# Key norms by turned keys and a DMA broadcast, and the front of each head in a new order

### Which function is being tuned?

```python
def l2_normalize(x):
    return x * lax.rsqrt(jnp.sum(x * x, axis=-1, keepdims=True) + RMS_EPS)

def dn_prepare(qkv, b, a, conv_w, a_log, dt_bias):
    qkv = jax.nn.silu(dwconv_centred(qkv, conv_w)).astype(jnp.float32)
    q, k, v = jnp.split(qkv, 3, axis=-1)
    q = l2_normalize(q.reshape(bsz, length, DN_HEADS, DN_HEAD_DIM)) * (DN_HEAD_DIM ** -0.5)
    k = l2_normalize(k.reshape(bsz, length, DN_HEADS, DN_HEAD_DIM))
    ...

def gated_delta_chunked(q, k, v, g, beta, s0):
    ...
    kk = jnp.einsum('nbhid,nbhjd->nbhij', kc, kc)
    a_mat = jnp.where(strict, bc[..., :, None] * kk * decay, 0.0)
    rhs = jnp.concatenate([vc * bc[..., None], kc * (bc * jnp.exp(gc))[..., None]], axis=-1)
    sol = lax.linalg.triangular_solve(a_mat, rhs, left_side=True, lower=True, unit_diagonal=True)
    ...
    def step(s, xs):
        u_i, w_i, qg_i, qk_i, kd_i, gl_i = xs
        v_new = u_i - jnp.einsum('bhcd,bhde->bhce', w_i, s)
        o_i = jnp.einsum('bhcd,bhde->bhce', qg_i, s) + jnp.einsum('bhij,bhje->bhie', qk_i, v_new)
        s = s * gl_i[..., None, None] + jnp.einsum('bhcd,bhce->bhde', kd_i, v_new)
        return s, o_i
```

### What does the change do?

The squares are no longer summed by TensorE. TensorE turns the raw keys (after SiLU) into bank 7 between the state steps, ScalarE squares and sums each turned chunk, takes the root, VectorE inverts, TensorE turns the 11 columns of 1/norm, ScalarE copies them out, a DMA stores them to DRAM and two DMAs load them back broadcast to all partitions. VectorE multiplies the keys by them out of SBUF, in four operations after the last of the chain. At the front, key-key products are first and no longer wait for the turned keys to be read; identity copies into `x_half` and `y_half` go from VectorE to GpSimd; the reading of turned keys, the query-key products' decay and the output gate go into levels 0 to 2 of the inverse; the projection's pieces, the convolutions, the values and the copies are put in other levels. For the first head the same steps stand ahead of the loop over heads.

```diff
+PREPARE_PM = GROUP_PM // 2
+LEVEL_SLOTS = 3 * 6
+EVAC_LEVEL = {1: 0, 3: 1, 5: 2}
 CHAIN_FILL = [8] * 4 + [3] * LAT + [7, 6, 6]
 NPIECE = len(PIECES)
 CONV_K = [(0, p, t) for p in range(NPIECE) for t in range(TAPS)]
 CONV_V = [(1, p, t) for p in range(NPIECE) for t in range(TAPS)]
-CONV_LEVEL = {2: CONV_K[0:5], 4: CONV_K[5:8], 5: CONV_K[8:10], 6: CONV_K[10:12]}
-CONV_REST = {0: CONV_V[10:13], 1: CONV_V[13:15]}
+CONV_LEVEL = {3: CONV_K[0:3], 4: CONV_K[3:5], 5: CONV_K[5:8], 6: CONV_K[8:10]}
+K_LEFT = 10
+CONV_REST = {1: CONV_V[10:12], 2: CONV_V[12:15]}
 CONV_FIRST = {lv: CONV_V[5 * lv:5 * lv + 5] for lv in range(3)}
 ROW_ORDER = [1, 2, 3, 0]
-KR = [list(range(0, 4)), list(range(4, C_A + 1)), [C_C0, C_C1, C_B]]
-NKN = 5
-KN_DONE = [1, 3, 5]
+KX = (NCK - 1) * P + 2
+NKN = 4
...
-        sq = nc.alloc_sbuf_tensor_at("k_squares", [P, CV], F32, offset=pad_at)
+        sq = nc.alloc_sbuf_tensor_at("k_squares", [P, 4, P], F32, offset=pad_at)
+        kx = nc.alloc_sbuf_tensor_at("key_rows", [P, KX], F32, offset=pad_at)
+        kx_dram = nc.dram_tensor("key_rows_dram", (1, NCK * P), F32).ap()
+        k_rt = nc.alloc_sbuf_tensor_at("k_rstd_turned", [NCK, P], F32, offset=core.w_ba_at)
...
+        KK_BANK, KT_BANK = (0, 1, 4), (2, 3, 5)
...
-        def pe_sums(pe, h):
-            pe.wait_ge(sqd, (h + 1) * NPIECE)
-            for c in range(NCK):
-                mm = pe.matmul(bank[7][:, c:c + 1], chunk(sq, c), mats[:, C_ONE, 0:1], start=True, stop=True)
-            mm.then_inc(ssd, 1)
-        def pe_key_rows(pe, h, kb):
+        def pe_turn_raw_keys(pe, h, kb):
+            a, b = KB[kb]
+            pe.wait_ge(silk, (h + 1) * NPIECE)
+            if kb:
+                pe.wait_ge(sqd, h * 3 + kb)
+            for c in range(a, b):
+                mm = pe.transpose(bank[7][:, (c - a) * P:(c - a + 1) * P], chunk(k_n[h % 2], c), mats[:, C_ID, :])
+            mm.then_inc(ktr, 1)
+        def pe_turn_key_scales(pe, h):
             pe.wait_ge(rcd, h + 1)
-            if kb:
-                pe.wait_ge(knd, h * NKN + KN_DONE[kb - 1])
-            for n, c in enumerate(KR[kb]):
-                mm = pe.matmul(bank[7][:, n * P:(n + 1) * P], k_stat[:, 1, c:c + 1].broadcast_to([P, P]), mats[:, C_ID, :], start=True, stop=True)
-            mm.then_inc(krd, 1)
+            pe.transpose(bank[7][0:NCK, 0:P], k_stat[:, 1, :], mats[:, C_ID, :]).then_inc(krt, 1)
...
-            def fill(slot):
-                if h + 1 < HEADS:
-                    pe_proj(pe, h + 1, slot * GROUP_PM // 4, (slot + 1) * GROUP_PM // 4)
             pe.wait_ge(knd, (h + 1) * NKN)
             if h:
                 pe.wait_ge(oad, h * 4)
+            pe.wait_ge(evac, (h + 1) * 6)
             for kb, (a, b) in enumerate(KB):
                 for c in range(a, b):
-                    mm = pe.transpose(bank[kb][:, (c - a) * P:(c - a + 1) * P], chunk(kn, c), mats[:, C_ID, :])
+                    mm = pe.matmul(bank[KK_BANK[kb]][:, (c - a) * P:(c - a + 1) * P], chunk(kn, c), chunk(kn, c), start=True, stop=True)
+                mm.then_inc(kkd, 1)
+            for kb, (a, b) in enumerate(KB):
+                for c in range(a, b):
+                    mm = pe.transpose(bank[KT_BANK[kb]][:, (c - a) * P:(c - a + 1) * P], chunk(kn, c), mats[:, C_ID, :])
                 mm.then_inc(ktd, 1)
-            fill(0)
-            fill(1)
-            for kb, (a, b) in enumerate(KB):
-                pe.wait_ge(kdd, h * 5 + TOK_DONE[kb])
-                for c in range(a, b):
-                    mm = pe.matmul(bank[kb][:, (c - a) * P:(c - a + 1) * P], chunk(kn, c), chunk(kn, c), start=True, stop=True)
-                mm.then_inc(kkd, 1)
-            fill(2)
             for n, u in enumerate((U_AF, U_BF, U_AB, U_BB)):
                 k, q = chunk(kn, CHUNK_OF[u]), core.q_dn[:, h, (n % 2) * 2:(n % 2) * 2 + P]
-                mm = pe.matmul(bank[3][:, n * P:(n + 1) * P], *((k, q) if n < 2 else (q, k)), start=True, stop=True)
+                mm = pe.matmul(bank[6][:, n * P:(n + 1) * P], *((k, q) if n < 2 else (q, k)), start=True, stop=True)
             mm.then_inc(qkq, 1)
-            if h:
-                pe.wait_ge(evac, (h + 1) * 6)
-                pe_turn_o(pe, h - 1)
-            fill(3)
+            if h + 1 < HEADS:
+                pe_proj(pe, h + 1, 0, PREPARE_PM)
...
+                if lv == 1:
+                    pe.wait_ge(kdd, h * 5 + TOK_DONE[q])
...
+                    at = lambda n: PREPARE_PM + n * (HALF_PM - PREPARE_PM) // LEVEL_SLOTS
...
+                if lv == 1 and h:
+                    pe.wait_ge(qkm, h + 1)
+                    pe_turn_o(pe, h - 1)
+                if lv == 2:
...
+                if fill and u in (1, 3, 5):
+                    pe_turn_raw_keys(pe, h + 1, u // 2)
             from_state(2)
-            if fill:
-                pe_sums(pe, h + 1)
             solve(2)
             filler(4 + LAT)
+            if fill:
+                pe_turn_key_scales(pe, h + 1)
             to_state(2)
-            if fill:
-                pe_key_rows(pe, h + 1, 0)
             from_state(3)
             filler(5 + LAT)
-            if fill:
-                pe_key_rows(pe, h + 1, 1)
             solve(3)
             filler(6 + LAT)
-            if fill:
-                pe_key_rows(pe, h + 1, 2)
...
-        def act_square_k(act, h):
-            act.wait_ge(cvk, (h + 1) * len(CONV_K))
-            for p, (a, b) in enumerate(PIECES):
-                act.wait_ge(silk, h * NPIECE + p + 1)
-                act.activation(sq[:, a:b], k_n[h % 2][:, a:b], ACT.Square).then_inc(sqd, 1)
+        def act_square_k(act, h, kb):
+            a, b = KB[kb]
+            act.wait_ge(ktr, h * 3 + kb + 1)
+            for c in range(a, b):
+                ins = act.activation(sq[:, c - a, :], bank[7][:, (c - a) * P:(c - a + 1) * P], ACT.Square, accum_out=k_stat[:, 0, c:c + 1])
+            ins.then_inc(sqd, 1)
...
-            act.wait_ge(ssd, h + 1)
-            act.activation(k_stat[:, 0, :], bank[7][:, 0:NCK], ACT.Sqrt, bias=core.eps[:, 0:1]).then_inc(rsd, 1)
+            act.wait_ge(sqd, (h + 1) * 3)
+            act.activation(k_stat[:, 0, :], k_stat[:, 0, :], ACT.Sqrt, bias=core.eps[:, 0:1]).then_inc(rsd, 1)
+        def act_key_scales(act, h):
+            act.wait_ge(krt, h + 1)
+            if h:
+                act.wait_ge(krs, 16 * h)
+            act.activation(k_rt[:, :], bank[7][0:NCK, 0:P], ACT.Copy).then_inc(krc, 1)
...
-            if h + 1 < HEADS:
-                act_evacuate(act, h + 1, 0)
...
+                act_silu_k(act, h + 1)
                 act_evacuate(act, h + 1, 3)
-                act_silu_k(act, h + 1)
-                act_square_k(act, h + 1)
+                for kb in range(3):
+                    act_square_k(act, h + 1, kb)
+                act_root_k(act, h + 1)
                 act_evacuate(act, h + 1, 4)
-                act_root_k(act, h + 1)
             solved(2)
+            if fill:
+                act_key_scales(act, h + 1)
...
-        def dve_norm(dve, h, bank_no):
+        def dve_norm(dve, h):
             kn = k_n[h % 2]
             blocks = lambda b0, b1: kn[:, b0 * BW:b1 * BW].rearrange("p (b w) -> p b w", w=BW)[:, :, 0:P]
-            ctx0 = CHUNK_AT[C_C0]
-            parts = [(0, blocks(0, 4), quad(7, 4)), (1, blocks(4, LAT), quad(7, LAT - 4)), (1, chunk(kn, C_A), bank[7][:, 3 * P:4 * P]),
-                     (2, kn[:, CHUNK_AT[C_B] + P - 2:CHUNK_AT[C_B] + P], bank[7][:, 3 * P - 2:3 * P]), (2, kn[:, ctx0:ctx0 + CTX], bank[7][:, 0:2 * P])]
-            for kb, keys, scales in parts:
-                if kb == bank_no:
-                    dve.wait_ge(krd, h * 3 + kb + 1)
-                    dve.tensor_tensor(keys, keys, scales, ALU.mult).then_inc(knd, 1)
+            scales = lambda b0, b1: kx[:, b0 * P:b1 * P].rearrange("p (b w) -> p b w", w=P)
+            ctx0, last = CHUNK_AT[C_C0], CHUNK_AT[C_B] + P - 2
+            dve.wait_ge(kri, 32 * (h + 1))
+            for keys, factor in ((blocks(0, 4), scales(0, 4)), (blocks(4, LAT + 1), scales(4, LAT + 1)),
+                                 (kn[:, last:last + 2], kx[:, KX - 2:KX]), (kn[:, ctx0:ctx0 + CTX], kx[:, (LAT + 1) * P:KX - 2])):
+                dve.tensor_tensor(keys, keys, factor, ALU.mult).then_inc(knd, 1)
...
-            dve.tensor_copy(x_h[:, :, :], one_h)
-            for kb, first, u0, u1 in TOK_OPS:
-                dve.wait_ge(ktd, h * 3 + kb + 1)
-                n = min(u1, LAT) - u0
-                if n > 0:
-                    dve.tensor_tensor(kr[:, u0:u0 + n, :], quad(kb, n), spread(col, u0, u0 + n, K_RSC, h), ALU.mult)
-                dve.tensor_tensor(kd[:, u0:u1, :], quad(kb, first + u1 - u0)[:, first:, :], spread(col, u0, u1, K_REST, h), ALU.mult).then_inc(kdd, 1)
-            if h:
-                dve_o_scale(dve, h - 1)
-            dve.wait_ge(dct, h * 4 + 4)
-            dve.tensor_copy(y_h[:, :, :], one_h).then_inc(unit, 1)
+            def keys(kb):
+                for bank_no, first, u0, u1 in TOK_OPS:
```

(110 more changed lines are left out.)

2 lines of the change are left out of this document (removed).

### What does the profiler show before the change?

The page is one execution under the profiler, slowest core; times in us unless marked ns, Lnnn a source line. Parts: engine busy times, 40 slices in busy tenths (PEclk is TensorE's granted clock), DMA queues, the critical chain, the costliest instruction groups (busy, mean ns, idle before and its releaser), DMA issues. The chain is left out here.

```text
span 1237.5 us, 22294 instructions; the slowest of 8 cores (1217.7 to 1237.5 us)
## 1 busy us (share of the span) xinstructions
PE 1066.6 (86%) x8953; PEld 923.0 (75%) x8953; DVE 686.7 (55%) x1539; ACT 448.0 (36%) x1012; POOL 168.9 (14%) x171
## 2 busy tenths in 40 slices
PE   5776799999898799898897897988988967589999
PEld 2444678888697598687696796886876956489998
DVE  0671075443167656758657667677576565236650
ACT  3370222324133434545435454445445354111000
POOL 0360010000222021022022202211220110000000
PEclk9857999999877788999999999999999979799999
DMA  9986781455210010010100100100100000399964
GB/s 275 281 251 172 226 265 42 136 146 149 81 52 18 1 50 17 2 50 18 50 4 16 50 18 1 50 18 2 50 18 2 33 1 2 90 318 323 324 217 159
DMA packets 50218, 123.07 MB, mean 99 GB/s; under 512 B 3084, under 2 KB 30340, under 8 KB 49093
## 3 DMA queue, kind: packets, MB, share of 16 engines
q1 hardware_dynamic: 50117, 121.65, 31.5%
HBM read 121.05 MB, written 0.59 MB: 98 GB/s over the span
## 5 line engine op out<-in xcount | busy, mean ns | idle before, releaser
L1153 PE MATMUL dn_bank<-h_hi,dn_w_lo 128*128 128x440 f32 (+1 forms) x384 | 154.6, 403 | 0.0
L1153 PE MATMUL dn_bank<-h_hi,dn_w_hi 128*128 128x440 f32 (+1 forms) x384 | 153.1, 399 | 0.7 <-ACT conv_in L1491 0.7
L1153 PE MATMUL dn_bank<-h_lo,dn_w_hi 128*128 128x440 f32 (+1 forms) x384 | 149.0, 388 | 0.0
L232 PE MATMUL ps_own<-h_attention,own_w 128*128 128x130 f32 (+1 forms) x640 | 83.2, 288 | 8.9 <-DMA own_w<-in_w_aq 4.9
L232 PEld LDWEIGHTS ps_own<-h_attention,own_w 128*128 128x128 f32 x640 | 79.3, 201 | 10.4 <-issue 9.5
L1712 DVE TENSOR_TENSOR p_masked<-dn_bank,constants 128x448 f16<-128x448 f32 x96 | 52.2, 585 | 60.7 <-PE dn_bank L1250 60.3
L232 PE MATMUL ps_late<-h,late_w 128*128 128x130 f32 x704 | 80.6, 278 | 4.0 <-DVE h L2095 4.0
L232 PEld LDWEIGHTS ps_late<-h,late_w 128*128 128x128 f32 x704 | 80.5, 193 | 4.2 <-issue 4.2
L1153 PEld LDWEIGHTS dn_bank<-h_hi,dn_w_hi 128*128 128x128 f32 x384 | 78.2, 204 | 3.6 <-issue 1.1
L1153 PEld LDWEIGHTS dn_bank<-h_hi,dn_w_lo 128*128 128x128 f32 x384 | 78.3, 204 | 3.0
L1153 PEld LDWEIGHTS dn_bank<-h_lo,dn_w_hi 128*128 128x128 f32 x384 | 77.7, 202 | 3.1
(11 more groups left out here) (328 smaller groups left out, 2323.9 us busy)
## 6 DMA issues: line engine op xcount, KB each, us to landing
late_w<-in_w_up SPq DMA_DIRECT2D x44, 512.0 KB, 14.2
mix_w_ada<-in_w_ada SPq DMA_DIRECT2D x16, 1024.0 KB, 12.7
down_w<-in_w_down SPq DMA_DIRECT2D x8, 1408.0 KB, 13.6
ffn_w_ada<-in_w_ada SPq DMA_DIRECT2D x8, 1024.0 KB, 7.8
dn_w_raw<-in_w_dn SPq DMA_DIRECT2D x16, 512.0 KB, 5.2
decay_rows<-decay_rows_dram SPq DMA_DIRECT2D x8, 960.0 KB, 4.7
x_line<-in_xT SPq DMA_DIRECT2D x8, 853.0 KB, 19.1
own_w<-in_w_aq SPq DMA_DIRECT2D x8, 512.0 KB, 10.5
```

The costliest lines, as they stand in the source:

```text
L232: mm = pe.matmul(out, w[:, k, :], x(k), start=(k == 0), stop=(k == self.kt - 1))
L1153: mm = pe.matmul(out, (w_lo if v == 2 else w_hi)[tile][:, k, :], (core.h_lo if v == 1 else core.h_hi)[:, k, t0:t0 + n], start=(k == 0 and ...
```

### How long did it take before?

| | before |
| --- | --- |
| time, median of 3 runs | 1250.56 us (1250.32 to 1256.45) |
| the profiled execution's own time | 1239.47 us |
| its span, slowest of 8 cores | 1237.5 us |
| TensorE busy | 1066.6 us (86%) |
| VectorE busy | 686.7 us (55%) |
| ScalarE busy | 448.0 us (36%) |
| GpSimd busy | 168.9 us (14%) |
| mean granted TensorE clock of that core | 0.924 |
| one head (start of the load of decay rows to the next) | 528.95 to 613.39 us |

### What was expected?

TensorE was taken as close to the limit, with waits for ScalarE and VectorE and its own queue the path at the chain's end; 4.0 us for 7 heads, 28 us, less 2: 1250.6 - 26, about 1224 us, range 1206 to 1241.

### Faster or slower?

The kernel now needs 2.3% less time.

The changed kernel takes 1219.85 us, the median of 6 runs, against 1250.44 us of the kernel before beside it. The ratio is 0.9766, with a 95% interval of 0.9734 to 0.9797: 2.3% faster. Ratios and their intervals are taken from the runs in which neither half of the chip's cores fell behind at a lower clock; medians are of all runs. The profiled execution took 1217.85 us (1239.47 before).

What follows compares the result with a forecast made beforehand.

Steps and rivals of the forecast that it cites:

- The chain was said to end about 4 us earlier per head: End of each head's chain: sums and rows go, 11 raw turns and one scales turn come; about 4 us at best.
- The step that was mis-sized: Sums of squares ahead of the second solve: 2.52 us in front of a solve whose right side is ready.
- The 11 raw turns: In the chain, in place of sums and rows: priced by the turn of 11 keys at 1.39 us.
- 2.9 us was the price: Rows of 1/norm in the chain: 1.06 us per 8 instructions, about 2.9 us for all 22, removed.
- The front was said to lose 1.7 us: Front, VectorE: the y_half copy (1.02 us) and qk_decayed (0.68 us) both leave the path, 1.7 us.
- The copy of `y_half`: Front: VectorE makes this copy after the decays and before B; 1.02 us leaves the path.
- The decayed query-key product (0.68 us): Front: qk_decayed stands ahead of level 0's mask on VectorE; its 0.68 us leaves the path.
- Two us were said to be given back: Two more convolutions heading the chain, half a projection group in level 5, key reads in levels 0 and 1: together 2 us.
- the 0.3 us that level 0 was to save: Level 0: reading turned keys replaces two convolutions of 3.39 us, for about the same time, say 0.3 us saved.
- The DMA round trip was said to be nearly hidden: Between turned scales and last statistics: load about 4 us, store some 2 more, within about 7 us available.
- the 2 us that were forecast: First head: its DMA round trip lies open, costing about 2 us, subtracted from the 28 us gain.
- 4.0 us was forecast: Net gain in each of 7 later heads: 4 + 1.7 + 0.3 - 2 = 4.0 us.

### Why was the prediction right, and which of its terms were off?

The change made the kernel 2.3% faster (ratio 0.9766, 0.9734 to 0.9797), 1219.85 us, where 1224 us was predicted. A head's time is told below in three parts: the chain, from the load of its decay rows to the output statistics; the front, from there to level 0's first mask; and the levels, from there to the next load.

**The main cause** is that TensorE's matmuls for the key norms are out of its queue at the end of each head's chain: 22 instructions of broadcast rows and 22 of one-column sums. The next head's decays start 1.71 us behind that chain's output statistics both before and after, so time saved in the chain comes through to the front. With the new order of the front but the old norms the kernel was only 0.8% faster than before (ratio 0.9917), with a chain of 36.85 us as before; the norms bring the rest, part of it through the clock (its mean head is 4.0 us longer than the changed kernel's, 2.4 us of it in the chain at full clock). Put back into the changed kernel with their results unused, the rows alone made it 1.4% slower (ratio to before 0.9905) and lengthened the chain by 2.4 us, and the sums alone made it 2.0% slower (0.9960): 1.2 us later to the second solve and 1.5 us by a lower granted clock behind them. Both intervals, 0.9858 to 0.9952 and 0.9910 to 1.0010, lie clear of the changed kernel's. At full clock nearly all that the chain gained, 2.3 of 2.4 us, is the rows' part; the sums' part shows in the clock.

**The chain was said to end about 4 us earlier per head; it ended 2.4 us earlier (36.85 to 34.43 us).** The step that was mis-sized is the sums. They took 2.52 us and hardly anything of it was gained: up to the second solve a head takes 24.61 us now and took 24.76. The 11 raw turns ahead of it hold the queue for 1.2 us, nearly what was estimated. But behind the sums the right side had always been ready, as in this head before:

```profile
551.31 0.61 DVE L1752 SCALAR_TENSOR_TENSOR r<-dn_bank,decay_columns,v_tok_scaled 128x128 f32<-128x128 f32 x2
...
553.71 0.69 PE L1403 MATMUL dn_bank<-r,decay_then_b_then_u 128*128 128x128 f32 x4
```

Now TensorE waits 1.00 us for it. Most of that comes from another part of the change. GpSimd's copy of the identity into `x_half` runs from 533.73 to 535.30 us, while VectorE works on a convolution ahead of the right side, which then takes 1.54 us. With the copy held back until the next head's decays the convolution took 0.67 us, the wait 0.22 us, and the solve came 0.8 us sooner. The Trainium skill (SBUF — State Buffer, "Who interferes with whom") says that a VectorE instruction with two SBUF inputs contends with a GpSimd instruction that reads SBUF, since its second input comes through a shared read interface. The trace agrees: the convolution has both inputs in SBUF and ends 0.47 us after the copy does. The rows gave 2.3 us (12.09 to 9.82 us from the second solve to the statistics), where 2.9 us was the price. That price added up busy times (1.06 us for 8), which overlap with the next instruction's; from their starts to the next start the 22 held the queue for 0.89 + 0.89 + 0.67 = 2.45 us, and the turn of the scales took 0.11 us back.

**The front was said to lose 1.7 us; it lost 1.1 us (12.50 to 11.42 us).** The copy of `y_half` left the path, for 0.95 us, as forecast; with that copy alone back on VectorE the front was 0.93 us longer. The decayed query-key product (0.68 us) left it too, and so did the output gate, but the scaling of the outputs came in their place (0.15 and 0.70 us), which the sum had forgotten.

**Two us were said to be given back in chain and levels.** The two convolutions at the head of the chain gave back nothing: with the old norms and the new front the second solve comes 24.76 us behind the load, as before. At full clock the levels gave back nothing (35.09 and 35.08 us), though key reads and half a projection group moved in; the 0.3 us that level 0 was to save is not seen either. But after a wait for the values' SiLU (2.19 us, up to 572.13 us) the granted clock was at 0.50 until about 575 us, and four of six heads lost 1.6 us there.

**The DMA round trip was said to be nearly hidden: it is.** The store took 1.3 us to release the loads and the broadcast 3.2 us to land (2 and 4 us were estimated), and in the later heads VectorE scales the keys without a wait for them. In the first head VectorE waited 4.1 us and TensorE 10.3 us. Still the first head did not lose the 2 us that were forecast. On the profiled core its stretch is 4.3 us shorter, but at a granted clock of 0.91 against 0.77; on two cores that both had 0.91 it took 79.17 us before and 77.85 us after, 1.3 us less. With the new front and the old norms, where there is no round trip, it took 73.0 us on one core (at 0.95). So, as far as stretches at different clocks can tell, the open round trip did cost time there, and the new order of the front paid for it.

**The clock was missing from the sum.** At full clock the traces give 84.44 - 80.93 = 3.5 us per head, where 4.0 us was forecast. The mean of six heads is 5.07 us shorter on the profiled core and 3.7 to 4.4 us on the seven others: before lost more to a lower clock, in its chain (38.45 instead of 36.85 us), than after loses in its levels. So 7 x 3.5 = 24.5 us come from the stretches at full clock. The rest, up to the 29 to 31 us measured, goes to the clock and the first head by the traces; no run held the clock fixed, so that share is not shown by experiment. The forecast of 26 us came near partly by luck: a chain priced 1.6 us too high stood against 2 us of giving back that did not come, and the clock that was left out worked in the change's favour.

### What carries over to other kernels?

Where an engine's queue is the path, work that nothing urgent waits for should leave it even at the price of a longer route: a store, a broadcast load and a wait of several microseconds cost nothing in the later heads, because 7 us of other work lay between. Price matmuls that are taken out by the time from their start to the next start, since their busy times overlap. Price a copy that is moved to GpSimd by what VectorE does at that moment, not by its own length. And before a gain of under 1 us in one stretch is believed, look at the granted clock of the stretches behind it: holding back the copy into `x_half` and putting the copy into `y_half` back on VectorE moved a stretch by 0.8 and 0.9 us exactly as meant, and the mean head stayed within 0.2 us.

### What did the runs show of the hardware that was not expected?

One-column matmuls can be followed by a fall of TensorE's granted clock to the lower of its two levels (0.50, 1.2 GHz) although the engine is busy without a gap. 22 of them in 2.51 us stood ahead of 4 us at 0.58 to 0.60 in six of six heads of the kernel that had only them put back; with only the broadcast rows put back the clock was 1.00 from 533 to 548 us, through all 22 of their instructions. Before the change the clock was 0.50 at 639 to 641 us, just behind the same sums, but in the head before it stayed at 1.00. Where the engine had waited, the clock falls too: in the changed kernel it was at 0.50 from 549 to 551 us, and 22 instructions that began at 547.72 us, after 3.83 us of waiting, took 4.35 us where they took 2.97 us before. The Trainium skill (TensorE: Matmul & The Clock Gate, "What's actually happening") puts the clock down to how busy TensorE has recently been. The rows agree for the falls behind waits. Behind the sums the profile shows the engine busy throughout, so there, as far as its busy time tells, they do not bear it out.

That a wait alone does not decide it is also shown. In the changed kernel a wait of 2.19 us in level 3 was followed by the lower clock; with the copy into `y_half` back on VectorE the wait at the same place was 2.20 us, and the clock stayed at 1.00 (windows of that kernel):

```profile
564.00:566.00 2.00, 1.44 (x20) 1.04 (x18) 1.38 (x3) 1.57 (x3) 0.00 (x0) 1.00 0.00 0
566.00:568.00 2.00, 0.37 (x3) 0.37 (x4) 1.41 (x3) 1.57 (x2) 0.00 (x0) 1.00 0.00 0
568.00:570.00 2.00, 2.00 (x26) 1.61 (x25) 0.00 (x0) 0.84 (x2) 0.00 (x0) 1.00 0.00 0
```

Why one falls and the other does not was not tried and stays open.
